# Block attention's scores and values, and the 256 by 256 mixes, as products of high and low float32r parts

### Which function is being tuned?

```python
def moba_attention(q, k, v):
    ...
    l_own = jnp.einsum('bhqd,bhsd->bhqs', qch, k_own) * scale - slopes[:, None, None] * dist_own
    l_own = jnp.where(dist_own >= 0, l_own, NEG_INF)
    ...
    p = jax.nn.softmax(logits, axis=-1)
    ...
    return (jnp.einsum('bhqns,bhqnsd->bhqd', p_sel, v_sel)
            + jnp.einsum('bhqs,bhsd->bhqd', p_own, v_own))

def pool_mixer(u, gate, w_pool, scale):
    ...
        outs.append((hi - lo) / cnt - ug[:, :, g])
    pooled = jnp.stack(outs, axis=2).astype(u.dtype)
    mixed = jnp.einsum('bsgc,gcd->bsgd', pooled, w_pool).reshape(B, S, POOL_W) * scale
    return mixed * jax.nn.silu(gate)
```

### What does the change do?

Each operand of block attention's scores and values is kept as a float32r high part, rounded by ScalarE, and a low part, subtracted by VectorE: query, key, value and probabilities. Each float32 matmul becomes three float32r matmuls into the same PSUM bank, the scores in the order of the parts (all row tiles of one product, then the next), the values in the order of the key blocks. Scores and the transposes of the probabilities start one contraction tile later in the gate unit. A transposed probability bank now counts as copied when VectorE's subtraction is done. In the last head the high and low parts of the output projection's tiles 8 to 14 and those of the probabilities alternate on ScalarE and VectorE, and the values come two tiles later. The pooling mix of each group is split in the same way and moves from before the group's fourth unit to two tiles into it. Allocation of semaphores and helpers that are only renumbered are left out.

```diff
@@ -265,8 +265,9 @@
         r_fh = at("r_fh", [P, T], xy_at + 11 * 2048, F32R)
 
         mo = Region((m_at, m_end))
-        a_v, a_q, a_k, a_vt, a_z = [mo(f"a_{n}", [P, T]) for n in "v q k vt z".split()]
-        a_l, a_pt = mo("a_l", [P, 1280]), mo("a_pt", [P, NT, T])
+        a_v, a_z = [mo(f"a_{n}", [P, T]) for n in "v z".split()]
+        a_qh, a_ql, a_kh, a_kl, a_vh, a_vl = [mo(f"a_{n}", [P, T], F32R) for n in "qh ql kh kl vh vl".split()]
+        a_l, a_ph, a_pl = mo("a_l", [P, 1280]), mo("a_ph", [P, NT, T], F32R), mo("a_pl", [P, NT, T], F32R)
         a_st = mo("a_st", [P, 12])
         a_strip = mo("a_strip", [P, T])
 
...
@@ -323,9 +324,15 @@
         p_w = at("p_w", [P, 4, 2, 2, P], kv1_at)
         po.stretches.pop(1)
         p_u = [po(f"p_u{i}", [P, 16 + T]) for i in range(2)]
+        s_at = [po.stretches[0][0] + 2112 * i for i in range(2)]
         p_s = [po(f"p_s{i}", [P, 16 + T]) for i in range(2)]
+        p_ph = [at(f"p_ph{i}", [P, T], s_at[i] + 64, F32R) for i in range(2)]
+        p_z, p_rc = po("p_z", [P, T]), po("p_rc", [P, 4, 16])
+        po.stretches.pop(0)
+        p_at = po.stretches[0][0]
         p_p = [po(f"p_p{i}", [P, T]) for i in range(2)]
-        p_z, p_rc = po("p_z", [P, T]), po("p_rc", [P, 4, 16])
+        p_pl = [at(f"p_pl{i}", [P, T], p_at + 2048 * i, F32R) for i in range(2)]
+        p_wh, p_wl = po("p_wh", [P, 2, 2, P], F32R), po("p_wl", [P, 2, 2, P], F32R)
         mm = Region((m_at + 32768, m_end), (kv1_at, kv1_at + 8192))
         c_q, c_z0, c_z1 = [mm(f"c_{n}", [P, T]) for n in "q z0 z1".split()]
         c_z = [c_z0, c_z1]
...
@@ -964,15 +973,10 @@
                 ml_unit(8, {14: ml_y})
 
 
-            def scores(n, q, k, geo, k0=None, all_taken=None):
-
+            def scores(n, q, k, geo):
 
                 pe.wait_ge(att_ok, n + 1)
                 for t, (b0, nb) in enumerate(geo):
-                    if k0 is not None and t < NT - 1:
-                        pe.wait_ge(att_k, k0 + t + 1)
-                    elif k0 is not None:
-                        all_taken()
                     pe.matmul(S[t][:, 0:nb * P], q[:, t * P:(t + 1) * P], k[:, b0 * P:(b0 + nb) * P],
...
@@ -1014,10 +1015,18 @@
                 def moba_scores():
 
                     taken(qb, 1)
-                    scores(i, a_q, a_k, CAUSAL, i * 3, lambda: taken(qb, 2))
-
-                unit(b, 6, qb, 3, behind={1: moba_scores} if last else {
-                    1: moba_scores, 11: lambda: moba_probs(i, (0, 1)), 14: lambda: moba_probs(i, (2, 3))})
+                    pe.wait_ge(att_ok, i + 1)
+                    pe.wait_ge(att_kh, i + 1)
+                    for m, (q, k) in enumerate(((a_qh, a_kh), (a_ql, a_kh), (a_qh, a_kl))):
+                        if m == 2:
+                            taken(qb, 2)
+                        for t, (b0, nb) in enumerate(CAUSAL):
+                            ins = pe.matmul(S[t][:, 0:nb * P], q[:, t * P:(t + 1) * P], k[:, 0:nb * P], start=m == 0, stop=m == 2)
+                            if m == 2:
+                                ins.then_inc(att_s, 1)
+
+                unit(b, 6, qb, 3, behind={2: moba_scores} if last else {
+                    2: moba_scores, 12: lambda: moba_probs(i, (0, 1)), 15: lambda: moba_probs(i, (2, 3))})
                 if not last:
                     moba_values(i)
 
@@ -1028,7 +1037,13 @@
 
             def moba_values(i):
 
-                values(i, a_pt, tok(a_vt), CAUSAL)
+                pe.wait_ge(att_c, i * 4 + NT)
+                for blk in range(NT):
+                    c = slice(blk * P, (blk + 1) * P)
+                    for m, (v, pt) in enumerate(((a_vh, a_ph), (a_vh, a_pl), (a_vl, a_ph))):
+                        ins = pe.matmul(S[0][:, blk * P:T], v[:, c], pt[:, blk, blk * P:T], start=blk == 0 and m == 0,
+                                        stop=blk == NT - 1 and m == 2, skip_group_check=True)
+                ins.then_inc(att_o, 1)
 
             moba_head(H4["moba"], Q2["moba"], 0)
             with pe.Fori(1, MO_HEADS - 1) as i:
@@ -1043,8 +1058,9 @@
             accumulate(b, 0, proj[0][:], range(4, 6), 4, ht_hi, ht_lo, (0, T), False, False, f, part=True)
             moba_probs(MO_HEADS - 1, (2, 3))
             accumulate(b, 0, proj[0][:], range(6, 8), 6, ht_hi, ht_lo, (0, T), False, False, f)
+            accumulate(b, 1, proj[0][:], range(8, 10), 0, ht_hi, ht_lo, (0, T), False, False, f, part=True)
             moba_values(MO_HEADS - 1)
-            accumulate(b, 1, proj[0][:], range(8, 15), 0, ht_hi, ht_lo, (0, T), False, False, f, part=True)
+            accumulate(b, 1, proj[0][:], range(10, 15), 2, ht_hi, ht_lo, (0, T), False, False, f, part=True)
             accumulate(b, 1, proj[0][:], range(15, 16), 7, ht_hi, ht_lo, (0, T), False, True, f)
 
             def wide(name, fresh):
@@ -1325,7 +1341,7 @@
                     wait(pe, swa_dve, "l03", i)
                 else:
                     pe.wait_ge(yh_f, i + XA_HEADS)
-                k0 = i * 9 + 3 * (MO_HEADS + g)
+                k0 = i * 9 + 3 * g
                 for t in range(NT):
                     if t < NT - 1:
                         pe.wait_ge(att_k, k0 + t + 1)
@@ -1449,18 +1465,20 @@
 
 
             for g in range(POOL_GROUPS):
-                for u in range(3):
-                    unit(H4["pool"], 8 * g + 2 * u, Q2["pool"], 4 * g + u)
-                wait(pe, pool_dve, "p", g)
-                if g:
-                    wait(pe, pool_dve, "y1", g - 1)
-                else:
-                    pe.wait_ge(weights_in, 16 * 6)
-                for d in range(2):
-                    for c in range(2):
-                        ins = pe.matmul(S[d][:], p_w[:, g, c, d, :], p_p[c][:], start=c == 0, stop=c == 1)
-                ins.then_inc(pool_pe.sem, 1)
-                unit(H4["pool"], 8 * g + 6, Q2["pool"], 4 * g + 3)
+                def pool_mix():
+
+                    pe.wait_ge(pool_lo, g + 1)
+                    if g:
+                        wait(pe, pool_dve, "y1", g - 1)
+                    for d in range(2):
+                        for c in range(2):
+                            for m, (w, x) in enumerate(((p_wh, p_ph), (p_wh, p_pl), (p_wl, p_ph))):
+                                ins = pe.matmul(S[d][:], w[:, c, d, :], x[c][:], start=c == 0 and m == 0,
+                                                stop=c == 1 and m == 2)
+                    ins.then_inc(pool_pe.sem, 1)
+
+                for u in range(4):
+                    unit(H4["pool"], 8 * g + 2 * u, Q2["pool"], 4 * g + u, behind={2: pool_mix} if u == 3 else {})
             merge("merge_p", YH_POOL)
 
 
@@ -1836,6 +1854,13 @@
                 for k in ks:
                     act.activation(ht_hi[:, k, :], xy[:, k, :], ACT.Copy).then_inc(norm_hi, 1)
 
+            def moba_copies(i, ts):
+
+                for t in ts:
+                    act.wait_ge(att_p, i * 4 + t + 1)
+                    act.activation(a_ph[:, 0:t + 1, t * P:(t + 1) * P],
+                                   TB[t % 2][:, 0:(t + 1) * P].rearrange("p (b n) -> p b n", n=P), ACT.Copy).then_inc(att_ph, 1)
+
             def moba_head(b, i, begun, last=False):
                 if not begun:
                     ahead(b, 0)
@@ -1843,11 +1868,13 @@
                 act.activation(a_v[:], proj[0][:], ACT.Copy).then_inc(bank_free[0], 1)
                 ahead(b, 2)
                 unit_in(b, 3)
-                act.activation(a_q[:], proj[1][:], ACT.Copy, scale=HEAD_SCALE).then_inc(bank_free[1], 1)
+                act.activation(a_qh[:], proj[1][:], ACT.Copy, scale=HEAD_SCALE).then_inc(att_qh, 1)
                 act.wait_ge(att_vt, i + 1)
                 act.wait_ge(att_ok, i + 1)
-                act.activation(a_vt[:], TB[0][:], ACT.Copy).then_inc(att_vc, 1)
+                act.activation(a_vh[:], TB[0][:], ACT.Copy).then_inc(att_vh, 1)
                 ahead(b, 4)
+                unit_in(b, 5)
+                act.activation(a_kh[:], proj[0][:], ACT.Copy).then_inc(att_kh, 1)
                 exps(i, a_st, a_l, CAUSAL, True)
                 ahead(b, 6, 1)
                 weighted(i, a_st, a_l, CAUSAL)
@@ -1857,7 +1884,7 @@
                     y_highs(range(8))
                     ahead(H4["wout"], 0, 1)
                 else:
-                    copies(i, a_pt, CAUSAL)
+                    moba_copies(i, range(NT))
                 unit_in(b, 7)
                 act.wait_ge(att_y, i + 1)
                 act.activation(a_z[:], proj[1][:], ACT.Tanh, scale=0.5).then_inc(moz_act.sem, 1)
@@ -1869,8 +1896,11 @@
             moba_head(n * 2 + H4["moba"], n, False, True)
 
             act.wait_ge(att_y, MO_HEADS)
-            y_highs(range(8, KT - 1))
-            copies(n, a_pt, CAUSAL)
+            y_highs(range(8, 11))
+            moba_copies(n, range(2))
+            y_highs(range(11, 13))
+            moba_copies(n, range(2, NT))
+            y_highs(range(13, KT - 1))
             ahead(H4["wout"], 1, 1)
             act.wait_ge(att_y, MO_HEADS + 1)
```

(49 more changed lines are left out.)

### What does the profiler show before the change?

The page is one execution under the profiler, slowest core; times in us unless marked ns, Lnnn a source line. Parts: engine busy times, 40 slices in busy tenths (PEclk is TensorE's granted clock), DMA queues, the critical chain, the costliest instruction groups (busy, mean ns, idle before and its releaser), DMA issues.

```text
span 3291.3 us, 39116 instructions
## 1 busy us (share of the span) xinstructions
PE 3271.6 (99%) x14927; PEld 2683.0 (82%) x14927; DVE 769.6 (23%) x1232; ACT 1078.8 (33%) x1656; POOL 1380.3 (42%) x593
## 2 busy tenths in 40 slices
PE   9999999999999999999999999999999999999999
PEld 8877788887888878788888888888888887788887
DVE  3574321013124434300011101111111124200201
ACT  6542323233246344322223323333222222222332
POOL 7543333333443433344443343334444444444443
PEclk9999999999999999999999999999999999999999
DMA  7522323323433422233333333233333333333342
GB/s 284 173 77 71 83 65 89 89 77 109 118 118 97 123 73 71 77 109 96 90 92 88 90 89 89 77 90 96 96 96 96 96 97 93 98 96 96 102 160 97
DMA packets 536618, 331.02 MB, mean 101 GB/s; under 512 B 17196, under 2 KB 511412, under 8 KB 535220
## 3 DMA queue, kind: packets, MB, share of 16 engines
q1 hardware_dynamic: 522228, 304.82, 32.8%
q10 hardware_dynamic: 14272, 24.52, 2.2%
HBM read 316.71 MB, written 12.58 MB: 100 GB/s over the span
## 4 chain that ended last, share of the span: by engine, by line
PE 66%; issue 23%; POOL 10%; ACT 0%; POOLq 0%; DVE 0%; ACTq 0%; DVEq 0%
PE proj L685 55%; POOL w_lo L664 10%; PE s L1475 3%; PE proj L1475 1%; PE t L1475 1%; PE s L1170 1%; PE t L710 1%; PE t L1170 1%; PE proj L1170 0%; PE s L1461 0%; PE s L1372 0%; PE t L685 0%; PE s L1254 0%; PE t L831 0%; PE s L1336 0%
## 5 line engine op out<-in xcount | busy, mean ns | idle before, releaser
L664 POOL TENSOR_TENSOR w_lo<-raw,w_hi 128x1024 fp32r<-128x1024 f32 x564 | 1378.2, 2454 | 1885.1 <-ACT w_hi L1514 1858.8
L685 PE MATMUL proj<-ht_hi,w_hi 128*128 128x512 f32 x3424 | 1357.9, 397 | 5.8 <-DVE g_qt L3055 3.3
L685 PE MATMUL proj<-ht_hi,w_lo 128*128 128x512 f32 x3424 | 1334.6, 390 | 0.0
L685 PE MATMUL proj<-ht_lo,w_hi 128*128 128x512 f32 x3424 | 1333.5, 389 | 0.0
L1514 ACT ACTIVATE w_hi<-raw 128x1024 fp32r<-128x1024 f32 x528 | 543.8, 1054 | 871.2 <-PE proj L685 707.1
L685 PEld LDWEIGHTS proj<-ht_hi,w_hi 128*128 128x128 f32 x3424 | 643.4, 188 | 148.1 <-issue 11.7
L685 PEld LDWEIGHTS proj<-ht_lo,w_hi 128*128 128x128 f32 x3424 | 643.6, 188 | 135.4 <-issue 5.8
L685 PEld LDWEIGHTS proj<-ht_hi,w_lo 128*128 128x128 f32 x3424 | 642.9, 188 | 135.9
L685 PE MATMUL proj<-yh,w_hi 128*128 128x512 f32 x368 | 143.2, 389 | 0.0
L685 PE MATMUL proj<-yl,w_hi 128*128 128x512 f32 x368 | 143.2, 389 | 0.0
L685 PE MATMUL proj<-yh,w_lo 128*128 128x512 f32 x368 | 143.2, 389 | 0.0
(11 more groups left out here) (567 smaller groups left out, 2853.2 us busy)
## 6 DMA issues: line engine op xcount, KB each, us to landing
raw<-in_w_in_dram SPq DMA_DIRECT2D x404, 512.0 KB, 3.8
raw<-in_w_out_dram SPq DMA_DIRECT2D x64, 512.0 KB, 3.9
raw<-in_xa_wkv_dram SPq DMA_DIRECT2D x16, 512.0 KB, 7.0
raw<-in_w_mem_kv_dram SPq DMA_DIRECT2D x16, 512.0 KB, 4.2
raw<-in_w_br_gla_dram SPq DMA_DIRECT2D x16, 512.0 KB, 3.9
raw<-in_w_br_pool_dram SPq DMA_DIRECT2D x16, 512.0 KB, 3.9
mem_tok<-in_mem_dram SPq DMA_DIRECT2D x8, 512.0 KB, 7.7
x_tok<-in_x_dram ACTq DMA_DIRECT2D x4, 1024.0 KB, 8.3
```

The costliest lines, as they stand in the source:

```text
L664: pool.tensor_tensor(w_lo[:, slot, :], raw[:, slot, :], w_hi[:, slot, :].bitcast(F32), ALU.subtract).then_inc(lo_done, 1)
L685: ins = pe.matmul(dst, w, x[:, kt, c0:c1], start=first and n == 0 and m == 0, stop=last and n == len(kts) - 1 and m == 2)
```

### What were the times without the change?

| | |
|---|---|
| median of 3 runs | 3293.04 us (3293.01 to 3293.38) |
| the profiled execution | 3293.08 us, its span 3291.3 us, granted TensorE clock 0.998 |
| PE busy | 3271.6 us, 99% of the span, 14927 matmul records |
| PE weight loads | 2683.0 us, 82% (they overlap the matmuls) |
| DVE, ACT, POOL busy | 769.6 us (23%), 1078.8 us (33%), 1380.3 us (42%) |
| chain of work that ended last | PE 66%, issue 23%, POOL 10% |

### What happened to the run time?

Run time stayed within half a per cent, up by 0.19%.

The changed kernel takes 3298.92 us, median of 19 runs (3298.03 to 3301.62), against 3293.01 us of the kernel before beside it (3291.14 to 3294.0, 19 runs). The ratio is 1.0019, 95% interval 1.0013 to 1.0026: slower by about 5.9 us. The profiled execution took 3298.18 us, its span is 3296.4 us, 5.1 us more than before.

The account below looks back on a forecast made before the run. The prediction took TensorE to bound the kernel, other engines counting only where it waits. Its terms, -2.9 - 3 + 4.5 + 5, were summed to about +4 us: 3297 us, range 3289 to 3304 us.

Parts of the forecast that it names:

- TensorE sets the end and only its own work and waits count: Whole change: TensorE runs almost without a gap, so its changes count in full; VectorE's and ScalarE's added work only where TensorE waits.
- The pooling mixes give back 2.9 us: Pooling mix: twelve products take 2.72 us instead of 3.44 us per group, so four groups save about 2.9 us.
- the 0.227 that was put in: Pooling mix: assumed 0.227 us per float32r product of 512 columns, read as 0.22 to 0.23 us between starts.
- Twelve sets of products in block attention give back 3 us, or nothing if 128 columns run slowly: Block attention's scores and values: about 1.9 us per set instead of 2.15; saves about 3 us, or nothing with slow 128-column products.
- the 1.9 us that were put in: Block attention: estimated TensorE time per set of scores or values, 3 x (0.227 + 0.17 + 0.12 + 0.12).
- TensorE will stand 0.9 us before the values of heads 0 to 4: Block attention, heads 0 to 4: values one tile nearer, subtraction behind the copy; TensorE stands about 0.9 us each, 4.5 us.
- The last head's order on VectorE costs 5 us: Last head: first probabilities' low halves stand behind three VectorE subtractions; transposes of row tiles 2 and 3 wait, about 5 us.
- the 0.93 us read from before: Last head: time taken for each VectorE subtraction for tiles 8 on, running from 777.53 in the kernel before.
- The way to the other side: Block attention: subtractions hide behind the remaining tile, last head's order costs nothing; 6 us of saved products remain, 3287 us.

### Why was the prediction right?

The prediction was 3297 us, slightly slower, with 3289 to 3304 as its range; 3298.92 us was measured. The main cause of the slowdown: in block attention TensorE waits for VectorE's subtractions that make the low half of the probabilities. With the products that need only high parts first in the values, and the last head's first two such subtractions ahead of its gate, and every product kept, the kernel took 3290.95 us, and the cross attention's values, the point behind block attention, began at 989.3 us instead of 996.8; before the change it was 989.0. Counted from the last scores ahead of block attention, the change had made this stretch 7.7 us longer (556.4 us instead of 548.7), and some 0.8 us of that is left (549.6). Such waits add 6.5 us by themselves, and TensorE's granted clock, which was 0.50 behind the longest of them, adds 1.3 us.

- *TensorE sets the end and only its own work and waits count.* Right: VectorE got 24.4 us more work and ScalarE 9.4 us, and of that only the waits of TensorE, and its lower clock behind one of them, showed in the time.
- *The pooling mixes give back 2.9 us.* Nearly: a mix fell from 3.44 to 2.8 us, and with the mixes alone changed the kernel took 3290.6 us, 2.7 under the kernel before. The products start 0.23 to 0.24 us apart in the mix, a little more than the 0.227 that was put in.
- *Twelve sets of products in block attention give back 3 us, or nothing if 128 columns run slowly.* The first of the two was nearly right. One head's scores took 1.92 us (561.28 to 563.20) against 2.16 before; the values took 2.03 us behind a wait, and in the last head, with none, 1.91 us, against 2.15 before. That makes about 2.3 us instead of 3: 6 x 0.24 + 5 x 0.12 + 0.24. The products cost the 1.9 us that were put in; what is missing goes to the first product behind a wait, 0.34 us to the next start instead of 0.23.
- *TensorE will stand 0.9 us before the values of heads 0 to 4, because they come one tile nearer and a subtraction stands behind the copy.* The mechanism was right and the size a little high: 0.71 us, five times, 3.6 us instead of 4.5. With the products that need only high parts first in the values the waits went, and a head took 49.26 us instead of 50.02.
- *The last head's order on VectorE costs 5 us.* The mechanism was right, and the term was split otherwise than said. The step was that VectorE makes the first low probabilities behind three low halves of the output projection, and that TensorE's transposes wait for them. They did, for 3.17 us and not 5. Low halves 8 to 10 took 0.63 us each (1.90 us for three) and not the 0.93 us read from before, which is 0.9 us of the difference; how the 5 was worked out the prediction does not say. What the step left out made up for it, and that is luck: VectorE's low halves 0 to 7 began at 771.95 instead of 767.88, since the scores and all that ScalarE does behind them came later, and TensorE waited 2.7 us for them instead of 1.0; and TensorE's granted clock fell to 0.50 behind the 3.17 us, which cost 1.3 us. Together the last head, from its scores to the cross attention's values, became 5.5 us longer: at its scores the changed kernel was 2.97 us behind (761.30 against 758.33), 0.68 of it from the tile by which the scores moved, and 7.8 at the end.

The sum for block attention is 3.6 + 2.9 + 1.7 us of added waits (TensorE's 9.5 against 1.3) and 1.3 us of the lower clock, less 2.3 us of saved products: 7.2 of the 7.7 us. The other 0.5 us are restarts of TensorE after a wait and gaps too short to be listed as one; that part is argued, not shown. The mixes take 2.7 us off, and the spans differ by 5.1. The profiled execution is one of the faster ones, and the medians differ by 5.9. The forecast terms add up to +3.6 us, and the products and waits measured come to +3.2. But one term was 2 us too high, two waits were not among them, and the clock was not either: that the sum came so near is in part luck. The way to the other side that the prediction named, 3287 us with every new wait hidden, lay outside its own range.

### What carries over to other kernels?

A matmul that is split into high and low parts is cheaper on TensorE only as long as the low part's subtraction is not what TensorE waits for: count, from the trace, the time between the last copy out of PSUM and the first product, before work is moved nearer to it. Order the products so that those which need only high parts come first; here that alone hid a subtraction of 0.7 us behind eight products. And where an engine in program order gets two kinds of work, the kind that frees a PSUM bank goes first: three subtractions and a gate ahead of two short ones made TensorE stand 3.2 us, and behind that it lost 1.3 us more at a granted clock of 0.50. Look at what the displaced work delays in turn: with only the two short ones moved ahead, a new wait of 1.45 us stood before the values.

### What did the runs show of the hardware?

A VectorE subtraction with both inputs in SBUF that starts while GpSimd runs its own is held until GpSimd is done. In the changed kernel such a subtraction of 128 x 512 took 2.46 us when it began inside a GpSimd subtraction (771.95, GpSimd to 773.86) and 2.88 us when it began just behind the start of one (776.74, GpSimd 776.58 to 779.07), and 0.63 us each in a stretch without GpSimd (three in 1.90 us from 781.57). It ended some 0.5 us after GpSimd both times, so it was held and not slowed. Both of TensorE's waits for the output projection's low halves, 1.65 and 1.08 us, end right behind such a held subtraction. The Trainium skill, page "SBUF — State Buffer", section "SBUF: two separate sides", says that VectorE with two SBUF inputs and a GpSimd operation that reads SBUF share a port pair under an exclusive lock, and that the one that comes second is blocked for the whole instruction; these rows agree, with 2.46 and 2.88 us against 0.63. The prediction's 0.93 us for each such subtraction was a mean over six free ones and a held one, which took 2.86 us (779.95, in the kernel before).

TensorE's granted clock fell to 0.50 towards the end of some long waits. In the last head of the changed kernel TensorE stood 1.08 us, did three products and stood 3.17 us, up to 783.81, and the clock was 0.50 from 783.2 to 786.5; with that wait cut to 0.53 us it stayed at 1.00. From the second transposes to the values the same matmuls took 4.85 us with the slow stretch and 3.56 without it. A long wait alone does not tell: one of 3.33 us further on came with a clock of 0.50 in the kernel before (1188.4 to 1191.7) and with 1.00 in the changed kernel.

Float32r products of 128 columns took three quarters of the time of those of 256, not half. In the values of the second head three products of 384 columns took 0.52 us (575.57 to 576.09), three of 256 columns 0.37 us (to 576.46) and three of 128 columns 0.28 us (to 576.74, the start of the next product). A set of four shapes, 1280 columns, took 0.64 us in the scores, 0.50 ns per column, against 0.45 ns for the 512-column products of the mix (0.23 us).
